# The second FFN's input product as seven block products in place of eight

## The diff under test

In `f2a` and `f2b`, the weights of one hidden chunk (gate and up columns) by the two halves of the contraction, and the inputs by the two halves of the contraction and the two halves of the tokens, are taken as 2 x 2 blocks. Their product is made by Winograd's form of Strassen's scheme, with 7 block products in place of 8. The block products have 4 contraction steps over half of the tokens: two tiles of 261 columns for group a, one of 512 for group b. Four sums of input blocks (`T`) are made once per stage on GpSimd; four sums of weight blocks (`S`) are made for each weight block, two on VectorE and two on GpSimd, one block ahead. Products that share a bank are accumulated onto each other; in between, ScalarE copies the bank's running value out (`s1`, `s16`, `s167`). VectorE adds the remaining products to these copies, ScalarE takes the silu, and VectorE multiplies, for each half of the tokens. The steps of the background layer norm come behind every second chunk. Buffers, the order of weight loads and the places of the tail's weights are moved to make room.

```diff
+        hflat = h_t["a"][:, :, :].rearrange("p c n -> p (c n)")
+        tsqv = VS[:, 2816:2816 + KC * 192].rearrange("p (c n) -> p c n", n=192)
+        kn = lambda a, n: a.rearrange("p (k n) -> p k n", n=n)
+        wsum = [{i: kn(xs_bf[:, (i - 1) * 1024:i * 1024], 256) for i in (1, 2, 3, 4)},
+                {1: kn(xs_bf[:, 4176:5200], 256), 4: kn(xs_bf[:, 5200:6224], 256),
+                 2: kn(VS[:, 6264:7288], 256), 3: kn(VS[:, 7288:8312], 256)}]
+        snap = {"s1": [scr[0][:, 0:522], scr[0][:, 522:1044]], "s16": [scr[1][:, 0:522], scr[1][:, 522:1044]],
+                "s167": [poolw[:, :, :, :].rearrange("p a b n -> p (a b n)").bitcast(F32)[:, 0:522],
+                         cwv[:, :, :].rearrange("p g n -> p (g n)").bitcast(F32)[:, 0:522]]}
...
+        class Quad:
+            def __init__(self, g, hh, xb, yb, cb):
+                self.H = g.W // 2
+                self.nh = len(yb)
+                self.w = self.H // self.nh
+                self.hh, self.xb, self.yb, self.cb = hh, xb, yb, cb
+                H, W = self.H, g.W
+                self.b11, self.b12 = hh[:, 0:4, 0:H], hh[:, 0:4, H:W]
+                self.b21, self.b22 = hh[:, 4:8, 0:H], hh[:, 4:8, H:W]
+                self.t1, self.t2, self.t4 = [kn(VS[:, i * 2088:i * 2088 + 4 * H], H) for i in range(3)]
+                self.t3 = self.b12
+            def bank(self, banks):
+                return ps[:, banks[0]:banks[0] + self.nh, 0:self.w]
+            def snap(self, name, u):
+                return snap[name][u % 2][:, 0:self.H]
+            def split(self, a):
+                return a.rearrange("p (t n) -> p t n", n=self.w)
+        QA = Quad(GA, h_t["a"], ([0, 1], [2, 3]), [6, 7], [4, 5])
+        QB = Quad(GB, h_t["b"], ([0], [1]), [2], [3])
+        def wblock(v):
+            return v[:, 0:4, 0:256], v[:, 4:8, 0:256], v[:, 0:4, 256:512], v[:, 4:8, 256:512]
...
+        def paced(st, u):
+            return u < 2 or u % 2 == 0 or st == "f2b" and u == FC - 1
...
+            def winograd(g, q, st, ln, hook):
+                def prod(u, n, banks, left, right, start):
+                    jj = u % 2
+                    ins = None
+                    for k in range(4):
+                        for i, b in enumerate(banks):
+                            ins = e.matmul(ps[:, b, 0:q.w], left[:, k, jj * 128:(jj + 1) * 128], right[:, k, i * q.w:(i + 1) * q.w],
+                                           start=(start and k == 0), stop=(k == 3), skip_group_check=not start)
+                    more = []
+                    if n == 4:
+                        more.append(("hi" if jj else "lo", (st, u // 2)))
+                    ins.then_inc(*P.mark(("p", st, u, n), *more))
+                def quarters(u):
+                    return wblock(wv((st, u // 2), KC, 512))
+                def p1(u):
+                    wsig((st, u // 2), 0).wait_ge(e, (st, u // 2))
+                    if u == 0:
+                        for k in range(4):
+                            h_ready(g, ln, k)
+                    take(q.xb[u % 2], V, ("m1", st, u))
+                    prod(u, 1, q.xb[u % 2], quarters(u)[0], q.b11, True)
+                def p2(u):
+                    wsig((st, u // 2), 1).wait_ge(e, (st, u // 2))
+                    if u == 0:
+                        for k in range(4, 8):
+                            h_ready(g, ln, k)
+                    take(q.cb, V, ("c11", st, u))
+                    prod(u, 2, q.cb, quarters(u)[1], q.b21, True)
+                def p3(u):
+                    V.wait_ge(e, ("c22", st, u))
+                    G.wait_ge(e, ("S", st, u // 2, 4))
+                    prod(u, 3, q.yb, wsum[(u // 2 + 1) % 2][4], q.b22, False)
+                def p4(u):
+                    A.wait_ge(e, ("s167", st, u))
+                    G.wait_ge(e, ("T", st, 4))
+                    prod(u, 4, q.xb[u % 2], quarters(u)[3], q.t4, False)
+                def p5(u):
+                    V.wait_ge(e, ("S", st, u // 2, 1))
+                    G.wait_ge(e, ("T", st, 1))
+                    take(q.yb, V, ("c12", st, u))
+                    prod(u, 5, q.yb, wsum[(u // 2 + 1) % 2][1], q.t1, True)
+                def p6(u):
+                    A.wait_ge(e, ("s1", st, u))
+                    G.wait_ge(e, ("T", st, 2))
+                    G.wait_ge(e, ("S", st, u // 2, 2))
+                    prod(u, 6, q.xb[u % 2], wsum[(u // 2 + 1) % 2][2], q.t2, False)
+                def p7(u):
+                    A.wait_ge(e, ("s16", st, u))
+                    G.wait_ge(e, ("T", st, 3))
+                    V.wait_ge(e, ("S", st, u // 2, 3))
+                    prod(u, 7, q.xb[u % 2], wsum[(u // 2 + 1) % 2][3], q.t3, False)
+                for u in range(FC + 1):
+                    if u < FC:
+                        p1(u)
+                    if u > 0:
+                        p5(u - 1)
+                        hook(u - 1)
+                        p4(u - 1)
+                    if u < FC:
+                        p6(u)
+                    if u > 0:
+                        p3(u - 1)
+                    if u < FC:
+                        p2(u)
+                        p7(u)
...
+            bg.add(ln_stats(GB, "2b", GB.tiles, 4))
+            def hook_f2a(u):
+                if paced("f2a", u):
+                    bg.step(1)
+                if u in (1, 3):
+                    i = 16 + u // 2
+                    ada(i, direct=ada_r(i))
+            winograd(GA, QA, "f2a", "2a", hook_f2a)
             bg.drain()
             ffn_out(GA, "o2a", "f2a", lambda oc: None)
             bg.add(ln_stats(GA, "3a", GA.tiles))
-            ffn_in(GB, "f2b", "2b", lambda j: bg.step(1))
+            winograd(GB, QB, "f2b", "2b", lambda u: bg.step(1) if paced("f2b", u) else None)
             bg.drain()
             tail(GB, "t", "f2b")
...
+            def winograd(q, st, behind, hook):
+                for sig, key in behind:
+                    sig.wait_ge(e, key)
+                def take_snap(name, n, free, u):
+                    P.wait_ge(e, ("p", st, u, n))
+                    if u >= 2:
+                        V.wait_ge(e, (free, st, u - 2))
+                    act(q.split(q.snap(name, u)), q.bank(q.xb[u % 2]), AF.Copy, (name, st, u))
+                def silu(name, ready, z, u):
+                    V.wait_ge(e, (ready, st, u))
+                    act(q.snap(name, u), q.snap(name, u), AF.Silu, (z, st, u))
+                for u in range(FC + 1):
+                    if u < FC:
+                        take_snap("s1", 1, "m1", u)
+                    if u > 0:
+                        hook(u - 1)
+                    if u < FC:
+                        take_snap("s16", 6, "hid", u)
+                    if u > 0:
+                        silu("s16", "c12", "z12", u - 1)
+                    if u < FC:
+                        take_snap("s167", 7, "hid", u)
+                        silu("s1", "c11", "z11", u)
...
+            def weight_sum(st, b, i):
+                key = (st, b)
+                a11, a12, a21, a22 = wblock(wv(key, KC, 512))
+                if b >= 2:
+                    P.wait_ge(e, ("p", st, 2 * b - 3, {1: 5, 3: 7}[i]))
+                wsig(key, 0).wait_ge(e, key)
+                if i == 1:
+                    wsig(key, 1).wait_ge(e, key)
+                    tt(wsum[(b + 1) % 2][1], a21, a22, ALU.add, ("S", st, b, 1))
+                else:
+                    tt(wsum[(b + 1) % 2][3], a11, a21, ALU.subtract, ("S", st, b, 3))
+            def winograd(g, q, st, hook):
+                def c22(u):
+                    s = q.split(q.snap("s167", u))
+                    P.wait_ge(e, ("p", st, u, 5))
+                    A.wait_ge(e, ("s167", st, u))
+                    tt(s, s, q.bank(q.yb), ALU.add, ("c22", st, u))
+                def mult1(u):
+                    P.wait_ge(e, ("p", st, u, 4))
+                    A.wait_ge(e, ("z11", st, u))
+                    tt(q.split(hid(g, u)[:, 0:q.H]), q.bank(q.xb[u % 2]), q.split(q.snap("s1", u)), ALU.mult, ("m1", st, u))
+                def c12(u):
+                    s = q.split(q.snap("s16", u))
+                    P.wait_ge(e, ("p", st, u, 3))
+                    A.wait_ge(e, ("s16", st, u))
+                    tt(s, s, q.bank(q.yb), ALU.add, ("c12", st, u))
+                def c11(u):
+                    s = q.split(q.snap("s1", u))
+                    P.wait_ge(e, ("p", st, u, 2))
+                    A.wait_ge(e, ("s1", st, u))
+                    tt(s, s, q.bank(q.cb), ALU.add, ("c11", st, u))
+                def mult2(u):
+                    A.wait_ge(e, ("z12", st, u))
+                    V.wait_ge(e, ("c22", st, u))
+                    tt(hid(g, u)[:, q.H:g.W], q.snap("s16", u), q.snap("s167", u), ALU.mult, ("hid", st, u))
+                for u in range(FC + 1):
+                    if u > 0:
+                        c22(u - 1)
+                        hook(u - 1)
+                        mult1(u - 1)
```

(145 more changed lines are left out.)

33 lines of the change are left out of this document (16 added, 17 removed).

## The computation

```python
D_MODEL, D_FF = 1024, 2816
def swiglu(h, w_in, w_out):
    gt, up = jnp.split(h @ w_in, 2, axis=-1)
    return (jax.nn.silu(gt) * up) @ w_out

# decoder_layer: first half-step FFN, then the mixers, then
    x = layer_norm(DN_ALPHA * x + gt2 * m, ln2_g, ln2_b)
    # second half-step FFN
    h = x * (1 + sc3) + sh3
    x = layer_norm(DN_ALPHA * x + FFN_RES * gt3 * swiglu(h, ffn2_w_in, ffn2_w_out), ln3_g, ln3_b)
```

## Baseline

| | |
|---|---|
| time, median of 3 runs | 1559.22 us (1553.76 to 1707.89) |
| the profiled execution: its time, its span | 1558.75 us, 1557.2 us |
| spans of the 8 cores in it | 1546.8 to 1557.2 us |
| TensorE busy with matmuls | 1478.2 us, 95% of the span |
| VectorE busy | 693.7 us, 45% |
| ScalarE busy | 483.4 us, 31% |
| GpSimd busy | 134.3 us, 9% |
| chain that ended last | TensorE 81%, DMA 9%, VectorE 3%, ScalarE 3% |

### Its profile

The page is one execution under the profiler, slowest core; times in us unless marked ns, Lnnn a source line. Parts: engine busy times, 40 slices in busy tenths (PEclk is TensorE's granted clock), DMA queues, the critical chain, the costliest instruction groups (busy, mean ns, idle before and its releaser), DMA issues.

```text
span 1557.2 us, 23882 instructions; the slowest of 8 cores (1546.8 to 1557.2 us)
## 1 busy us (share of the span) xinstructions
PE 1478.2 (95%) x9252; PEld 857.5 (55%) x9322; DVE 693.7 (45%) x950; ACT 483.4 (31%) x699; POOL 134.3 (9%) x251
## 2 busy tenths in 40 slices
PE   1999999999999999999999999999999999999995
PEld 1666666444444567766654654445666665444455
DVE  0243324565212466772377676246531134441256
ACT  1221112243112374571137455114431111421124
POOL 2011111110010000000000000000100001001000
PEclk9999999999999999999999999999999999999998
DMA  9999989979667686554558855456698465578312
GB/s 199 161 166 190 202 179 192 178 143 223 127 101 165 137 212 190 153 122 92 108 129 196 222 139 116 97 119 139 134 184 159 72 127 101 114 169 141 77 62 96
DMA packets 95007, 227.00 MB, mean 146 GB/s; under 512 B 10880, under 2 KB 36224, under 8 KB 94720
## 3 DMA queue, kind: packets, MB, share of 16 engines
q0 software_dynamic: 37104, 124.11, 48.8%
q1 hardware_dynamic: 57216, 99.22, 20.5%
q10 hardware_dynamic: 576, 2.14, 0.4%
HBM read 299.64 MB, written 40.11 MB: 218 GB/s over the span
## 4 chain that ended last, share of the span: by engine, by line
PE 81%; DMA 9%; DVE 3%; ACT 3%; issue 2%; SPq 1%; POOL 0%; DVEq 0%; ACTq 0%; POOLq 0%
PE ps L327 73%; PE ps L581 4%; DMA ring<-ffn_w_in 4%; DMA VS<-R 4%; PE ps L463 3%; DMA XS<-tp_dr 1%; DVE VB L941 1%; DVE VB L944 1%; PE ps L344 1%; ACT L651 1%; ACT scr L651 1%; ACT rstd_sb L651 1%; DVE R L941 0%; DMA wp_dr<-mean_sb 0%; SPq L1616 0%
## 5 line engine op out<-in xcount | busy, mean ns | idle before, releaser
L327 PE MATMUL ps<-hB,ring 128*128 128x512 bf16 x2000 | 446.5, 381 | 16.1 <-ACT scr L651 7.7
L327 PE MATMUL ps<-hA,ring 128*128 128x348 bf16 x2880 | 433.8, 310 | 4.1 <-ACT scr L651 2.0
L327 PE MATMUL ps<-R,ring 128*128 128x348 bf16 (+1 forms) x2230 | 381.9, 331 | 8.5 <-DMA ring<-ffn_w_in 7.8
L327 PEld LDWEIGHTS ps<-hA,ring 128*128 128x128 bf16 x2880 | 277.9, 97 | 153.5 <-issue 6.1
L327 PEld LDWEIGHTS ps<-hB,ring 128*128 128x128 bf16 x2048 | 200.2, 98 | 255.6 <-issue 21.8
L327 PEld LDWEIGHTS ps<-R,ring 128*128 128x128 bf16 x2240 | 218.3, 98 | 166.0 <-issue 8.7
L941 DVE TENSOR_TENSOR R<-ps,scr 128x1024 bf16<-128x1024 f32 (+2 forms) x108 | 123.8, 1152 | 407.7 <-PE ps L327 354.1
L651 ACT ACTIVATE scr<-ps 128x1024 f32<-128x1024 f32 (+1 forms) x132 | 136.0, 1031 | 533.4 <-PE ps L327 522.4
L651 ACT ACTIVATE scr<-VB 128x1044 f32<-128x1044 f32 (+3 forms) x56 | 51.5, 919 | 312.0 <-DVE VB L944 119.8
L944 DVE SCALAR_TENSOR_TENSOR VB<-ps,modT,XS 128x1024 f32<-128x1024 f32 (+4 forms) x56 | 54.8, 981 | 94.5 <-PE ps L327 65.1
L941 DVE TENSOR_TENSOR VB<-VB,mean_sb 128x512 f32<-128x512 f32 (+4 forms) x90 | 82.1, 913 | 0.2 <-issue 0.2
(11 more groups left out here) (160 smaller groups left out, 871.5 us busy)
## 6 DMA issues: line engine op xcount, KB each, us to landing
ring<-ffn_w_in POOLq DMA_DIRECT2D x88, 512.0 KB, 10.5
ring<-w_in POOLq DMA_DIRECT2D x40, 512.0 KB, 8.6
ring<-ffn_w_out POOLq DMA_DIRECT2D x48, 352.0 KB, 7.6
ring<-w_ada POOLq DMA_DIRECT2D x32, 512.0 KB, 10.5
XS<-tp_dr SPq DMA_DIRECT2D x48, 288.0 KB, 4.8
tp_dr<-VS SPq DMA_DIRECT2D x32, 288.0 KB, 9.5
XS<-x_b SPq DMA_DIRECT2D x16, 512.0 KB, 9.0
VS<-R SPq DMA_DIRECT2D x128, 64.0 KB, 6.2
```

Of the source, the lines that this page charges most:

```text
L327: ins = e.matmul(o, lt, rt[:, c0:c0 + n], start=(k == 0), stop=(k == nk - 1))
```

## Measured

Change in run time: +4.7%.

The kernel after took 1630.76 us (median of 4 runs, 1625.34 us the fastest), the kernel before 1556.9 us beside it: 1.047 times as long, 95% interval 1.0412 to 1.0527. Medians are over all executions, ratios over those alone in which neither die ran at a lower granted clock than the other. The prediction had 1545 us.

A forecast was written before the change was run, and what follows sets the result against it. The prediction took TensorE to bound the kernel where the change acts. Removed work of 32 us, less 12 for waits at the starts, 1 for a weight sum and 5 for stalls, gave 14 us less: 1545 us, range 1529 to 1568 us.

The forecast's parts named there:

- the steady state: In f2a and f2b, VectorE near 5.9 us per chunk against TensorE's 6.2 to 6.6; some 5 us of stalls, mostly f2b.
- The rival that the prediction named: VectorE, slowed by GpSimd's sums or longer weight sums, paces both stages at 7.6 us per chunk; near 1580 us; slower by over 2%: 0.07.
- Removed work: Fewer or narrower TensorE matmuls in f2a and f2b: group b saves 18.8 us, group a 12.5; together about 32 us.
- Waits at the starts: At the starts of f2a and f2b, TensorE waits for ScalarE's first copy: about 6 us lost each, 12 together.
- The stage ahead, the mixer's output product: Ahead of f2a, a sum of weights put among the mixer's last sums adds about 1 us.

## Looking back

### Why the prediction was wrong

The prediction had a gain of 14 us, 1545 us; measured were 1630.76 us, 1.047 times the time before.

**The main cause: GpSimd's weight sums ran beside VectorE's norm steps, and VectorE's operations with two SBUF inputs waited for them.** The prediction priced VectorE at 5.9 us per hidden chunk from operations that had run with GpSimd idle, and expected 5 us of stalls. That step failed: the steady state lost 42 us of waits, and with the clock behind them 63 us. VectorE's own work was priced high enough: five operations of 0.70 us, a weight sum of 0.68 us and half a norm step of 2.5 us are 5.4 us per chunk. But in the kernel after, the norm step's two operations took 2.34 and 2.95 us in place of 1.2 and 1.3 us, while an operation on PSUM and one SBUF tensor kept its 0.69 us. Each pair of weight sums on GpSimd took about 5.3 us. TensorE waited 16 times, 42 us in all, for the product behind them. This is shown: with the weight sums only started after that product, nothing else changed, the norm operations were back at 1.22 and 1.28 us, the waits fell to 0.2 us, the two stages from 369.0 to 306.0 us, and the kernel took 1576.46 us. Leaving the sums out gave no shorter stages, and making them on VectorE, which gives it more work, brought the norm operations back to 1.22 and 1.28 us as well (1588.58 us). The Trainium skill, page "SBUF — State Buffer", section "Who interferes with whom", states that a VectorE instruction with two SBUF inputs contends with a GpSimd instruction that reads SBUF, and that one with at most one SBUF input, outside its two-port modes, does not. The Trainium skill, page "SBUF — State Buffer", section "Summary: rules for kernel authors", has the one that is issued second blocked until the first finishes. The trace agrees: the operation with one SBUF input kept its 0.69 us, and the multiplication of 1.28 us took 1.67 us more, less than the 2.1 us of a GpSimd sum that was already under way.

**The clock came on top, and no term had it.** After 15 of the 16 waits of 2.3 to 3.1 us the next products ran at half the clock: a block product of eight matmuls spanned up to 1.95 us in place of 1.07. The granted clock was 0.89 and 0.92 over the two stages against 1.00 before, and 0.97 and 0.98 once the sums were moved. Of the 63 us that moving them gave back, 42 are the waits themselves; the other 21 fit what the clock lost, for TensorE's busy time in the two stages fell from 309.8 to 284.2 us with the same matmuls, though that share was not isolated.

**The rival that the prediction named was the right one, priced too low.** "VectorE, slowed by GpSimd's sums" stood there as the strongest way to the other side, at 1580 us and at 7.6 us per chunk. The chunks took about 8.5 us (188.0 us over 22) and 8.2 us, and costs outside these stages were added, 9.8 us ahead of them and 4.6 us in the tail. It was called unlikely (0.07 for over 2% slower) with no row of VectorE and GpSimd at once.

**Removed work: right in size.** Group b's matmuls cost what was said, 0.86 us less per chunk. Group a's cost 113 ns each (eight in 0.905 us), not 118, so 56 of them take 6.3 us and save about 18 us in place of 12.5. Both groups together come to 37 us, where the prediction had about 32.

**Waits at the starts: right.** 12 us were forecast for the first copy behind the last sums of the stage before; the profile has 7.1 and 6.6 us, and 3.5 us more at the start of `f2a`, where the first product waited for VectorE. With the sums started later the first wait was 10.8 us; with the stage ahead mended as well it was 6.7 us.

**The stage ahead, the mixer's output product: 1 us forecast, 9.8 measured.** Two things overlap there. GpSimd's input sums of 3.8 to 5.1 us stretched VectorE's 1.21 us additions to as much as 5.15 us. Behind that stood the transfers: more weight loads were issued in this stage than before, and the residual inputs landed after 10.8 us in place of 6.2. Moving the input sums to VectorE alone left the stage at 36.5 us; reordering the weight loads as well (four later, two earlier) brought it to 29.9 us, against 27.6 before. Changing the loads alone was not tried.

**The tail: nothing forecast, 4.6 us measured.** VectorE waited 11.4 us for a residual input of the tail. The change lets these loads start only near the end of `f2b`, but that alone costs little: with the same start and the weight sums left out, or made on VectorE, the tail took 98.2 and 97.0 us, against 96.5 before. The longer tails come with GpSimd's weight sums, which hold back the tail's weight loads on the same engine until they fall together with the residual inputs. With the sums started later the first residual inputs took 17.5 us to land in place of 5.6, the waits for them were 26.8 us in all and the tail took 109.4 us. How late loads slow the others is read from traces; a mended order was not tried.

With the weight sums later, group a's input sums on VectorE and the weight loads reordered, the kernel took 1563.91 us and is within 0.5% of before (ratio 1.0028): the two stages are 11.7 us shorter (303.4 against 315.1 us), and the tail, 12.4 us longer, takes that back. If its tail could be had in 98.2 us, the kernel would come to about 1553 us against 1561.67 before; that is an estimate from two runs, and no run has both. The seven products do save time, about a third of the 37 us that their matmuls save; of the rest, 16.1 us are waits for ScalarE's copies, 13.3 of them at the two starts.

### What to carry to other kernels

A spare engine is not free capacity: before work goes to GpSimd, list which VectorE operations with two SBUF inputs will run at the same time, and price each at its own time plus what is left of the GpSimd operation when it begins (here 1.1 and 1.7 us more, with sums of 2.1 us). If they must coexist, order them by a wait, so that the stretched operation is one that nobody waits for; here one wait on a product that was due anyway gave back 54 of 74 us. Look too at what else the spare engine issues: its loads come late behind its sums. And when a schedule is made tight, look for the next limit in the transfers whose start was moved to make room for it.

### What the runs showed of the hardware that had not been expected

- GpSimd's subtraction on 128 x 1024 bf16 took 2.1 us alone and up to 3.1 us beside VectorE; VectorE's took 0.68 us, against 1.21 us on f32. So a sum put on GpSimd cost three times as much engine time and blocked VectorE as well. The Trainium skill, page "GPSIMD Engine Reference", section 3.1, has an elementwise add of two f32 tensors of 2048 elements at 1.96 times VectorE's time; the runs show 3.1 times on bf16.
- Whether an operation is stretched hangs on who began first: a subtraction that began 0.3 us ahead of GpSimd's sum kept its 1.22 us, and the multiplication after it took 2.96 us.
- 15 of the 16 waits of 2.3 to 3.1 us were followed by a stretch at half the clock (1.2 GHz), so such a wait cost about half as much again: 63 us came back for 42 us of waits. The length of the wait does not decide alone: one of 2.72 us in `f2b`, and one of 2.41 us there for a copy of ScalarE's, were followed by matmuls at the full clock.
- GpSimd's sums also delay the loads that the same engine issues: three of the tail's weight loads were issued within 2.2 us behind the last sums, where they are spread over 25 us without sums, and the tail took 109.4 in place of 98.2 us.
